# First norm of a transformer layer on eight cores: shift weights stationary by column blocks, rows of the first chunk finished and multiplied block by block, three modulation sums moved

## The chip, the cores and the metric

The kernel runs on the 8 cores of one Trainium2 chip. Every core works on the whole sequence, rotated so that its own 128 tokens come first, and writes its own 128 rows of the result; nothing passes between cores. The metric is the device time of the slowest core, in microseconds. The profile is that of the slowest core of one execution. Engines: PE is TensorE (PEld its weight loads), DVE is VectorE, ACT is ScalarE, POOL is GpSimd, SP is SyncE, which issues nearly all transfers.

## The reference, cut to what matters

```python
m_lat = split(silu(c)     @ w_ada + b_ada, 9)      # shift, scale, gate for each of 3 sub-layers
m_ctx = split(silu(c_ctx) @ w_ada + b_ada, 9)
# first sub-layer; x is 1024 x 1024, ctx is 256 x 1024, w_in is 1024 x 5632, w_out is 2816 x 1024
h = rmsnorm(x, g_pre) * (1 + scale) + shift        # the first norm
a, b = split(h @ w_in, 2)
x = x + 0.5 * gate * rmsnorm((silu(a) * b) @ w_out, g_post)
# then the same for ctx, token mixing (attention and gated linear attention), and a second FFN
```

All in float32. The change is about `shift` and `scale` of the first norm, the norm of the first 512 tokens, and where the vectors of the later sub-layers are computed.

## The kernel before

**Layout.** Activations lie transposed: the 1024 features are eight block rows (k = 0 to 7) of 128 partitions, tokens run along the free axis. There are three chunks: q = 0 the first 512 tokens, q = 1 the 256 context tokens, q = 2 the second 512. Each float32 operand of a product is split in two fp32r parts, high (ScalarE, `n1_high`, `s_high`) and low (VectorE, `n1_low`, `s_low`), and a product is three matmuls (`split3`, lines 59 to 63): high by high, high by low, low by high. So a block row k of a chunk enters a product when both its parts are there.

**Modulation.** The nine modulation vectors come in two ways. The shift of the first norm is a product on TensorE: `shift_tensor` (L336) takes two columns, silu(c) and silu(c_ctx), as stationary operand and moves the eight row blocks of the weights past them (512 columns at a time); ScalarE copies the two rows of 1024 (L349), TensorE turns them back into columns by eight transposes (L344), VectorE adds the bias (L353). All others are sums on VectorE (L358): one instruction multiplies a 128 x 1024 tile of transposed weights by the spread-out silu vector and sums along the free axis. The 16 of the scale of the first norm (8 blocks, latent and context) are made at the start (`ada_a_pair`) and end in `ada_a_finish`; the other 80, "units", are spread over the first FFN, one at a time: `ada_load(n)` on SP loads a tile once unit n - 1 is done, `ada_unit(n)` on VectorE uses it.

**The start.** SP issues in the order of L2841 ff.: four weight tiles of the scale and four of the shift in turn, two more of the scale, x of q = 0, constants, two more of the scale, four of the shift, the first FFN weights, the context, FFN weights, x of q = 2. TensorE: the conditioning vectors spread (L325), half of the shift, the sums of squares of q = 0 (`n1_sum`, L626, a matmul with ones), the rest of the shift, the turns, then products. VectorE: all 16 sums, the gains, `n1_scale` for six rows, the shift's add, then lows.

**First products** (`first_tensor`). `plain_rows(((0, 0), (0, 1)), 0)` multiplies two output tiles of q = 0, row by row as they come; the sums of squares of q = 1 and 2 are put between the rows of the third tile; then the context and the second half. The root of q = 2 (`n1_rooted`, L632) leads a chain of splits on ScalarE and VectorE; `b_lo_s` counts the lows, and SP's first `ada_load` waits for the last of them.

**The loop of the first FFN.** 22 passes n, the first two in plain form, the others of seven products (Strassen form, twelve matmuls of 512 columns each) and two context products (24 of 256), in the order p0 p1 p2 c0 p3 p4 p5 p6 c1 on TensorE. VectorE's order in a pass is written out (`first_vector`, L1090 ff.): s_low 3, 4, unit(0), c11, s_low 5, 6, unit(1), s_low 7, four sums for the next pass's weights, s_low of the next pass 0, unit(2), u2, u4, c12, next s_low 1, (odd passes: a turn), u3, c22, unit(3), next s_low 2, c21, and in odd passes the context product and three turns. Even passes hold the silu half, odd ones the other, with more work on VectorE. TensorE's product p_i waits for s_low i of its pass. In the last pass (21), y_low(0) and y_low(1), the lows of the first two slices of the FFN's second product, stand in the same order; y_low(2) and (3) follow the loop, then the last unit and the gains, then the other slices. SP's order follows the same pattern (`first_sync`), with the y loads among the stores of u.

## Time and profile before

| | |
|---|---|
| median of 3 runs | 1302.83 us (1300.37 to 1309.0) |
| profiled execution, time | 1308.38 us |
| its span, slowest core (0) | 1306.6 us |
| its fastest core (5) | 1293.3 us |
| PE busy | 1255.3 us, 96% |
| PE weight loads busy | 1037.3 us, 79% |
| DVE busy | 911.2 us, 70% |
| ACT busy | 541.4 us, 41% |
| DMA, mean | 188 GB/s |
| chain that ended last | PE 77%, DVE 11%, DMA 6%, ACT 3% |

Busy times are sums over the span; matmuls overlap their neighbours, so a busy PE isn't necessarily at its peak. A group's line names the line of the kernel, engine, operation, what is written and read, the count, then busy time and mean ns. In a timeline the first two numbers are start and duration in us, and the bracket behind a row is the idle time before it and what ended it. A row of a stage gives its limits and length in us, then the busy time of PE, PEld, DVE, ACT and POOL, each with its count, the granted TensorE clock as a share of full speed, the busy share of the transfer engines and GB/s. The distance between starts is what a matmul costs in a row of them.

### The profile page before, as it was taken

To read this page: it belongs to the slowest core of one execution; us is meant where nothing else is said; L and a number is where in the kernel's file an instruction comes from. 1 tells how busy PE (TensorE), PEld (TensorE's weight loads), DVE (VectorE), ACT (ScalarE), POOL (GpSimd) and SP (SyncE) were. 2 spreads that over 40 slices of the span, in tenths; PEclk is the share of its full clock that TensorE was granted. 3 is DMA by queue.
4 is the path that set the end of the run, shared out by engine and by line. 5 is a ranking of instruction groups with operands and counts; after the bars stand their busy time and mean duration, and the time that the engine had idled before them with its cause. 6 is when DMAs were issued, how large, how long until landed. Compare 5 with 4: busy or idle time off the path is not lost.

```text
span 1306.6 us, 17156 instructions; the slowest of 8 cores (1293.3 to 1306.6 us)
## 1 busy us (share of the span) xinstructions
PE 1255.3 (96%) x6333; PEld 1037.3 (79%) x6333; DVE 911.2 (70%) x1358; ACT 541.4 (41%) x851; POOL 241.9 (19%) x363
## 2 busy tenths in 40 slices
PE   5999999999999999999899999999989999996998
PEld 1578888888888888888788888889778887685886
DVE  4668586887787888888756565788773342647886
ACT  2465222223222222222355454465454334446674
POOL 0025234333333433343300020000002100000000
PEclk9988888999999999999899999999999999997999
DMA  8701865756767656766889775488521000258792
GB/s 278 247 25 52 246 205 167 252 176 212 227 204 225 226 197 215 229 206 206 249 268 298 234 235 176 150 253 259 162 81 49 2 17 1 80 211 289 257 338 97
DMA packets 94133, 245.04 MB, mean 188 GB/s; under 512 B 11457, under 2 KB 25185, under 8 KB 91105
## 3 DMA queue, kind: packets, MB, share of 16 engines
q1 hardware_dynamic: 86306, 220.86, 52.8%
q0 software_dynamic: 7744, 23.08, 5.6%
q8 instruction: 51, 0.84, 0.3%
q14 instruction: 32, 0.26, 0.1%
HBM read 205.87 MB, written 38.03 MB: 187 GB/s over the span
## 4 chain that ended last, share of the span: by engine, by line
PE 77%; DVE 11%; DMA 6%; ACT 3%; issue 3%; SPq 1%; DVEq 0%; ACTq 0%
PE bank L61 23%; PE bank L63 22%; PE bank L62 22%; DMA ada_w<-in_w_ada 4%; PE bank L626 2%; DMA x<-in_x_t 2%; PE bank L2000 1%; DVE ada_w L358 1%; PE bank L2019 1%; DVE s_lo L731 1%; PE bank L466 1%; PE bank L1902 1%; DVE b_lo L689 1%; PE bank L2008 1%; PE bank L1933 1%
## 5 line engine op out<-in xcount | busy, mean ns | idle before, releaser
L61 PE MATMUL bank<-b_hi,s_hi 128*128 128x512 f32 x624 | 253.2, 406 | 4.4 <-DVE s_lo L731 2.5
L62 PE MATMUL bank<-b_lo,s_hi 128*128 128x512 f32 x624 | 249.5, 400 | 0.0
L63 PE MATMUL bank<-b_hi,s_lo 128*128 128x512 f32 x624 | 249.1, 399 | 0.0
L61 PEld LDWEIGHTS bank<-b_hi,s_hi 128*128 128x128 f32 x624 | 121.7, 195 | 31.1 <-DVE s_lo L731 6.2
L63 PEld LDWEIGHTS bank<-b_hi,s_lo 128*128 128x128 f32 x624 | 121.5, 195 | 25.6
L62 PEld LDWEIGHTS bank<-b_lo,s_hi 128*128 128x128 f32 x624 | 121.7, 195 | 24.6 <-issue 1.5
L61 PE MATMUL bank<-yu_hi,yw_hi 128*128 128x512 f32 x308 | 121.9, 396 | 5.7 <-DVE yu_lo L1288 5.6
L358 DVE CUSTOM_DVE_ANT_0 ada_w<-ada_w,cond_context 128x1024 f32<-128x1024 f32 x80 | 99.1, 1239 | 34.0 <-DMA ada_w<-in_w_ada 33.5
L62 PE MATMUL bank<-yu_lo,yw_hi 128*128 128x512 f32 x308 | 120.9, 392 | 0.0
L63 PE MATMUL bank<-yu_hi,yw_lo 128*128 128x512 f32 x308 | 120.8, 392 | 0.0
L904 POOL DMA_DIRECT2D w2s<-in_f_out x88 | 62.2, 711 | 236.6 <-DMA w_s<-w2s 154.5
L61 PE MATMUL bank<-bc_hi,s_hi 128*128 128x256 f32 x352 | 101.6, 289 | 0.0
L63 PE MATMUL bank<-bc_hi,s_lo 128*128 128x256 f32 x352 | 101.3, 288 | 0.0
L62 PE MATMUL bank<-bc_lo,s_hi 128*128 128x256 f32 x352 | 101.3, 288 | 0.0
L1285 DVE TENSOR_TENSOR yw_lo<-yw_raw,yw_hi 128x512 fp32r<-128x512 f32 x77 | 54.7, 711 | 59.8 <-ACT yw_hi L1273 59.7
L726 ACT ACTIVATE s_hi<-comb 128x512 fp32r<-128x512 f32 x80 | 47.9, 623 | 114.5 <-PE bank L63 114.5
L731 DVE TENSOR_TENSOR s_lo<-comb,s_hi 128x512 fp32r<-128x512 f32 x80 | 55.1, 709 | 55.3 <-ACT s_hi L726 55.3
L941 ACT ACTIVATE v<-v 128x512 f32<-128x512 f32 x40 | 25.3, 632 | 158.2 <-DVE v L1002 158.2
L1273 ACT ACTIVATE yw_hi<-yw_raw 128x512 fp32r<-128x512 f32 x77 | 48.4, 629 | 75.6 <-DMA yw_raw<-in_f_out 44.7
L61 PEld LDWEIGHTS bank<-yu_hi,yw_hi 128*128 128x128 f32 x308 | 58.5, 190 | 19.4 <-DVE yw_lo L1285 6.8
L2444 DVE TENSOR_TENSOR g_lo<-g_raw,g_hi 128x2048 fp32r<-128x2048 f32 (+1 forms) x42 | 72.2, 1778 | 1.2 <-ACT g_hi L2134 1.1
L726 ACT ACTIVATE s_hi<-w_raw 128x512 fp32r<-128x512 f32 x88 | 52.2, 622 | 49.8 <-PE bank L63 49.8
(344 smaller groups left out, 2785.4 us busy)
## 6 DMA issues: line engine op xcount, KB each, us to landing
ada_w<-in_w_ada SPq DMA_DIRECT2D x80, 512.0 KB, 4.3
w_raw<-in_f_in SPq DMA_DIRECT2D x44, 512.0 KB, 6.7
g_raw<-in_f_in SPq DMA_DIRECT2D x11, 2048.0 KB, 13.5
yu_raw<-u_op SPq DMA_DIRECT2D x77, 256.0 KB, 4.6
w2s<-in_f_out POOLq DMA_DIRECT2D x88, 128.0 KB, 4.0
w_s<-w2s POOLq DMA_DIRECT2D x44, 256.0 KB, 3.7
u_op<-v SPq DMA_DIRECT2D x44, 256.0 KB, 4.4
yw_raw<-w_s SPq DMA_DIRECT2D x44, 256.0 KB, 3.7
```

Source lines behind the costliest of these rows:

```text
L61: pe.matmul(acc, w[0], x[0], start=start, stop=False)
L62: pe.matmul(acc, w[0], x[1], start=False, stop=False)
L63: return pe.matmul(acc, w[1], x[0], start=False, stop=stop)
L358: dve.tensor_tensor_reduce(out=junk, in0=w, in1=by, scale=1.0, scalar=0.0, op0=ALU.mult, op1=ALU.add, accum_out=out).then_inc(ada_mul, 1)
L626: pe.matmul(acc, ones[:, :], n1_sq[:, i % 4, 0:acc.shape[-1]], start=k == 0, stop=k == DK - 1)\
L726: act.activation(s_hi[slot(g)][:, :, :], s_source(n, e), ACT.Copy).then_inc(s_hi_s, 1)
L731: dve.tensor_tensor(s_lo[slot(g)][:, :, :], s_source(n, e), s_hi[slot(g)][:, :, :].bitcast(F32), ALU.subtract)\
L904: pool.dma_start(w2s[:, a], f1_out[2 * p + a].rearrange("p (h m) -> p h m", h=2)[:, :, x * P:(x + 1) * P])\
L941: act.activation(v_block(b), v_block(b), ACT.Silu).then_inc(silu_s, 1)
L1273: act.activation(yw_hi[t][:, :], yw_raw[t][:, :], ACT.Copy).then_inc(s_hi_s, 1)
L1285: dve.tensor_tensor(yw_lo[t][:, :], yw_raw[t][:, :], yw_hi[t][:, :].bitcast(F32), ALU.subtract)\
L2444: return dve.tensor_tensor(dst, src, hi.bitcast(F32), ALU.subtract)
```

## The change

Four things. (1) The shift weights are loaded as four blocks of 256 output columns and are the stationary operand; the two silu columns move. The result is already in columns: copy, rows and turns go. Each block feeds two rows k, so the shift is added in four steps (`shift_vector(p)`). (2) The rows of q = 0 are finished in pairs: scale sums of the latent stream first (`A_ORDER`, `latent_gains`), scale, shift, split, and TensorE multiplies rows 0 to 3, then does block 2, rows 4 and 5, block 3, rows 6 and 7. The sums of squares of q = 1 and 2 stand in front of and behind the third tile's rows instead of between them. (3) SP's order: two tiles of the scale, then x of q = 0 at once, then the rest; x of q = 2 waits for shift block 1. (4) Units: passes 10, 12 and 14 get a fifth slot at their end, slots 2 and 3 of the last pass and the unit behind the loop are gone, so the 80th unit and the gains stand at slot 1 of the last pass.

```diff
-        shift_w = [put(f"shift_w{k}", [P, D], F32, at=kb((48 if k < 4 else 164) + 4 * k)) for k in range(DK)]
-        shift_rows = put("shift_rows", [2, D], F32, at=kb(16))
-        ada_a_w = [put(f"ada_a_w{k}", [P, D], F32, at=kb((32, 36, 40, 44, 0, 4, 140, 144)[k])) for k in range(DK)]
+        cond_col = put("cond_col", [P, DK, 2], F32, at=kb(92))
+        PARTS = DK // 2
+        shift_w = [put(f"shift_w{p}", [P, DK, 2 * P], F32, at=kb((156, 172, 180, 188)[p])) for p in range(PARTS)]
+        ada_a_w = [put(f"ada_a_w{k}", [P, D], F32, at=kb(32 + 4 * k)) for k in range(DK)]
...
+        def shift_load(sp, p):
+            sp.dma_start(shift_w[p][:, :, :], w_shift[:, :, 2 * p * P:2 * (p + 1) * P].rearrange("k p m -> p k m"))\
+                .then_inc(shift_in[p], 16)
...
-        UNIT_SLOTS = [(n, i) for n in range(2, FJ) for i in range(4) if (n, i) != (8, 0)]
+        UNIT_SLOTS = [(n, i) for n in range(2, FJ) for i in range(5 if n in (10, 12, 14) else 4)
+                      if (n, i) not in ((8, 0), (FJ - 1, 2), (FJ - 1, 3))]
...
+        def shift_columns(p):
+
+            return bank[:, 3 + p % 2, 4 * p:4 * p + 4]
+
+        def shift_tensor(pe, p):
+            if p == 0:
                 pe.wait_ge(cond_silu, 1)
-            for k in part:
-                pe.wait_ge(shift_in[k // 2], 32)
-                for i in range(2):
-                    last = pe.matmul(bank[0:2, 2 + i, :], cond_col[:, k], shift_w[k][:, i * BANK:(i + 1) * BANK],
-                                     start=(k == 0), stop=(k == DK - 1))
-                last.then_inc(shift_mm, 1)
-
-        def shift_turn(pe):
-            pe.wait_ge(shift_out, 1)
-            pe.wait_ge(consts_in, CONSTS)
-            for k in range(DK):
-                last = pe.transpose(bank[:, 1, 2 * k:2 * k + 2], shift_rows[:, k * P:(k + 1) * P], ident[0:2, 0:2])
+            if p >= 2:
+                pe.wait_ge(shift_done, p - 1)
+            pe.wait_ge(shift_in[p], 16)
+            for j in range(2):
+                for k in range(DK):
+                    last = pe.matmul(shift_columns(p)[:, 2 * j:2 * j + 2], shift_w[p][:, k, j * P:(j + 1) * P],
+                                     cond_col[:, k], start=(k == 0), stop=(k == DK - 1))
             last.then_inc(shift_mm, 1)
 
-        def shift_scalar(act):
-            act.wait_ge(shift_mm, DK)
-            act.activation(shift_rows[:, :], flat(bank[0:2, 2:4]), ACT.Copy).then_inc(shift_out, 1)
-
-        def shift_vector(dve):
-            dve.wait_ge(shift_mm, DK + 1)
-            dve.tensor_tensor(mods[:, 0], bank[:, 1, 0:2 * DK].rearrange("p (k c) -> p k c", c=2), bada_sb[:, 0],
-                              ALU.add).then_inc(gains_done, 1)
-            dve.wait_ge(gains_done, 2)
+        def shift_vector(dve, p):
+            dve.wait_ge(shift_mm, p + 1)
+            dve.tensor_tensor(mods[:, 0, 2 * p:2 * p + 2], shift_columns(p).rearrange("p (k c) -> p k c", c=2),
+                              bada_sb[:, 0, 2 * p:2 * p + 2], ALU.add).then_inc(shift_done, 1)
...
+        A_ORDER = ((0, 0), (1, 0), (0, 1), (1, 1), (2, 0), (3, 0), (2, 1), (3, 1), (4, 0), (5, 0), (6, 0), (7, 0),
+                   (4, 1), (5, 1), (6, 1), (7, 1))
+
+        def ada_a_sum(dve, k, c):
+
+            at = A_ORDER.index((k, c))
+            dve.wait_ge(cond_silu, 3 + 2 * c)
             dve.wait_ge(ada_a_in[k // 2], 32)
-            for c in range(2):
-                if k == 0:
-                    dve.wait_ge(cond_silu, 3 + 2 * c)
-                for i in range(2):
-                    done = 2 * k + 2 * c + i
-                    if done >= 2:
-                        dve.wait_ge(ada_mul, done - 1)
-                    modulation(dve, mods[:, 1, k + i, c:c + 1], ada_a_w[k + i][:, :], cond_all[c][:, :], ada_a_junk[:, i])
+            before = [i for i, x in enumerate(A_ORDER[:at]) if (x[0] == k if c else x[0] == k - 2 and x[1] == 0)]
+            if before:
+                dve.wait_ge(ada_mul, before[-1] + 1)
+            modulation(dve, mods[:, 1, k, c:c + 1], ada_a_w[k][:, :], cond_all[c][:, :],
+                       ada_a_w[k][:, :] if c else ada_a_junk[:, k % 2])
+
+        def latent_gains(dve, k0, k1):
+
+            if k0 == 0:
+                dve.wait_ge(mods_in, 32)
+            dve.wait_ge(ada_mul, A_ORDER.index((k1 - 1, 0)) + 1)
+            link(dve, "dve", dve.tensor_tensor(mods[:, 1, k0:k1, 0:1], mods[:, 1, k0:k1, 0:1], bada_sb[:, 1, k0:k1, 0:1],
+                                               ALU.add))
+            link(dve, "dve", dve.scalar_tensor_tensor(out=gain_pre[:, 0, k0:k1, 0:1], in0=mods[:, 1, k0:k1, 0:1],
+                                                      scalar=1.0, in1=pre_sb[:, 0, k0:k1, 0:1], op0=ALU.add,
+                                                      op1=ALU.mult))
...
+            if q == 2:
+                sp.wait_ge(shift_mm, 2)
...
-            if q == 0 and k == 0:
-                act.wait_ge(gains_done, 2)
+            if q == 0 and k % 2 == 0:
+                act.wait_ge(shift_done, k // 2 + 1)
...
-            def context_sums(k):
-                if k == DK - 2:
-                    for j in range(4):
-                        n1_sum(pe, 1, j)
-
-            def later_sums(k):
-                if k < 2:
-                    n1_sum(pe, 1, 4 + 2 * k)
-                    n1_sum(pe, 1, 5 + 2 * k)
-                else:
-                    n1_sum(pe, 2, k - 2)
-
-            plain_rows(pe, ((0, 0), (0, 1)), 0, beside=context_sums)
-            plain_rows(pe, ((1, 0),), 0, beside=later_sums)
-            n1_sum(pe, 2, 6)
-            n1_sum(pe, 2, 7)
+            def shifts(k):
+                if k in (3, 5):
+                    shift_tensor(pe, (k + 1) // 2)
+
+            plain_rows(pe, ((0, 0), (0, 1)), 0, beside=shifts)
+            for k in range(DK):
+                n1_sum(pe, 1, k)
+            plain_rows(pe, ((1, 0),), 0)
+            for k in range(DK):
+                n1_sum(pe, 2, k)
+            pe.wait_ge(consts_in, 32)
...
-                    if UNIT_AT.get((n, i), LAST_UNIT) < LAST_UNIT:
+                    if (n, i) in UNIT_AT:
...
+                unit(4)
             y_low(dve, 2)
             y_low(dve, 3)
             u_low(dve, H - 1)
-            ada_unit(dve, LAST_UNIT)
...
-            for k in range(4):
-                ada_a_load(sp, k)
-                if k % 2:
-                    shift_load(sp, k - 1)
-                    shift_load(sp, k)
-            ada_a_load(sp, 4)
-            ada_a_load(sp, 5)
+            ada_a_load(sp, 0)
+            ada_a_load(sp, 1)
             x_load(sp, 0)
-            for t, src in ((bada_sb, b_ada), (pre_sb, pre), (post_sb, post), (const_sb, consts_d)):
-                sp.dma_start(t[:], src).then_inc(consts_in, 16)
-            ada_a_load(sp, 6)
-            ada_a_load(sp, 7)
-            for k in range(4, DK):
-                shift_load(sp, k)
+            ada_a_load(sp, 2)
+            ada_a_load(sp, 3)
+            for t, src in ((bada_sb, b_ada), (pre_sb, pre)):
+                sp.dma_start(t[:], src).then_inc(mods_in, 16)
+            shift_load(sp, 0)
             w1_load(sp, 0)
+            shift_load(sp, 1)
+            for p in (2, 3):
+                ada_a_load(sp, 2 * p)
+                ada_a_load(sp, 2 * p + 1)
+                shift_load(sp, p)
             x_load(sp, 1)
             w1_load(sp, 1)
+            for t, src in ((post_sb, post), (const_sb, consts_d)):
+                sp.dma_start(t[:], src).then_inc(consts_in, 16)
             x_load(sp, 2)
             first_sync(sp)
...
-            shift_tensor(pe, range(4))
             for k in range(DK):
                 n1_sum(pe, 0, k)
-            shift_tensor(pe, range(4, DK))
-            shift_turn(pe)
+            shift_tensor(pe, 0)
+            shift_tensor(pe, 1)
             first_tensor(pe)
             second_tensor(pe)
 
         @block.vector
         def _(dve):
-            for k in range(0, DK, 2):
-                ada_a_pair(dve, k)
-            ada_a_finish(dve)
-            for k in range(6):
+            for k, c in A_ORDER[:8]:
+                ada_a_sum(dve, k, c)
+            latent_gains(dve, 0, 4)
+            for k in range(4):
                 n1_scale(dve, 0, k)
-            shift_vector(dve)
-            for k in range(DK):
-                if k < 4:
-                    s_low(dve, 0, (0, 2, 1, 3)[k])
-                n1_low(dve, 0, k)
-                if 3 <= k < 5:
-                    n1_scale(dve, 0, k + 3)
+            shift_vector(dve, 0)
+            s_low(dve, 0, 0)
+            n1_low(dve, 0, 0)
+            s_low(dve, 0, 2)
+            n1_low(dve, 0, 1)
+            shift_vector(dve, 1)
+            s_low(dve, 0, 1)
+            n1_low(dve, 0, 2)
+            n1_low(dve, 0, 3)
+            s_low(dve, 0, 3)
+            for p in (2, 3):
+                for k in (2 * p, 2 * p + 1):
+                    ada_a_sum(dve, k, 0)
+                latent_gains(dve, 2 * p, 2 * p + 2)
+                for k in (2 * p, 2 * p + 1):
+                    n1_scale(dve, 0, k)
+                shift_vector(dve, p)
+                for k in (2 * p, 2 * p + 1):
+                    n1_low(dve, 0, k)
+            for k in (4, 5, 6):
+                ada_a_sum(dve, k, 1)
             s_low(dve, 1, 0)
+            ada_a_sum(dve, 7, 1)
             s_low(dve, 1, 1)
+            context_gains(dve)
             for q in (1, 2):
                 for i in range(DK + 2):
                     if i >= 2:
```

## Rows read from the trace of the kernel before

**Rows 1.** spans and mean granted TensorE clock of the cores

```profile
core 0: 1306.6 us, clock 0.964
...
core 2: 1298.8 us, clock 0.984
```

**Rows 2.** stages, core 0 then 2: busy by engine (count), PEclk, DMA share, GB/s

```profile
60.00:100.00 40.00, 40.00 (x162) 30.96 (x161) 21.31 (x34) 24.48 (x41) 11.15 (x14) 0.81 0.07 20
...
60.00:100.00 40.00, 40.00 (x196) 31.58 (x195) 21.60 (x35) 26.20 (x45) 11.74 (x14) 1.00 0.08 24
```

**Rows 3.** chain of waits to the first product: start, us, what

```profile
8.54 20.71 DMA x<-in_x_t
...
29.95 9.31 PE bank L626 x16
39.26 6.97 PE bank L336 x16
...
49.88 0.47 PE bank L61
```

**Rows 4.** timeline of the start, VectorE, ScalarE

```profile
9.42 1.23 DVE L358 CUSTOM_DVE_ANT_0 ada_a_junk<-ada_a_w,cond_latent 128x1024 f32<-128x1024 f32 x1 [9.42 <-DMA ada_a_w<-in_w_ada]
...
48.02 0.17 DVE L353 TENSOR_TENSOR mods<-bank,bada_sb 128x16 f32<-128x16 f32 x1 [3.19 <-PE bank L344]
...
81.13 0.69 ACT L632 ACTIVATE n_r<-bank,eps 128x512 f32<-128x512 f32 x1 [4.28 <-PE bank L626]
```

**Rows 5.** stages of the start, core 0; columns as in rows 2

```profile
33.00:38.00 5.00, 5.00 (x11) 2.06 (x11) 4.54 (x7) 1.89 (x3) 0.00 (x0) 0.86 0.99 347
...
48.00:53.00 5.00, 3.12 (x14) 2.60 (x15) 4.89 (x9) 5.00 (x10) 0.00 (x0) 1.00 0.96 290
```

**Rows 6.** small matmuls: eight turns, eight of one column, 36 of 128 columns

```profile
47.32 0.57 PEld L344 LDWEIGHTS bank<-const_sb,shift_rows 2*128 2x128 f32 x8 [2.04 <-ACT shift_rows L349]
...
1089.76 0.54 PEld L1921 LDWEIGHTS bank<-ones,gla_tf 128*64 128x64 f32 x8
...
L2019 PE MATMUL bank<-p_t,kv_t 128*128 128x128 f32 x36 | 4.3, 275 | 0.0
...
L626 PEld LDWEIGHTS bank<-n_sq,ones x48: 190/221/338, 29.9 to 79.9; 128*128 128x128 f32 x48
```

**Rows 7.** chain of waits, products and sums of squares

```profile
50.34 0.23 PE bank L62
...
60.35 0.26 PE bank L63
...
70.59 1.05 PE bank L626 x2
```

**Rows 8.** end of the first FFN: timeline, chain of waits, stage

```profile
631.83 1.23 DVE L358 CUSTOM_DVE_ANT_0 ada_w<-ada_w,cond_context 128x1024 f32<-128x1024 f32 x1 [3.64 <-DMA ada_w<-in_w_ada]
...
636.80 0.40 PE L61 MATMUL bank<-yu_hi,yw_hi 128*128 128x512 f32 x1
...
646.42 0.77 PE L61 MATMUL bank<-yu_hi,yw_hi 128*128 128x512 f32 x1 [3.59 <-DVE yu_lo L1288]
...
651.46 0.43 PE bank L63
...
645.00:650.00 5.00, 3.58 (x9) 2.87 (x10) 5.00 (x8) 1.06 (x3) 3.44 (x4) 0.54 0.92 323
```

**Rows 9.** timeline of passes 10, 11 and 15

```profile
366.96 1.23 DVE L358 CUSTOM_DVE_ANT_0 ada_w<-ada_w,cond_context 128x1024 f32<-128x1024 f32 x1 [1.77 <-DMA ada_w<-in_w_ada]
...
376.87 1.21 DVE L358 CUSTOM_DVE_ANT_0 ada_w<-ada_w,cond_context 128x1024 f32<-128x1024 f32 x1
...
382.38 1.23 DVE L358 CUSTOM_DVE_ANT_0 ada_w<-ada_w,cond_context 128x1024 f32<-128x1024 f32 x1 [0.35 <-DMA ada_w<-in_w_ada]
...
471.11 0.28 PE L61 MATMUL bank<-bc_hi,s_hi 128*128 128x256 f32 x1
...
474.91 0.69 DVE L731 TENSOR_TENSOR s_lo<-comb,s_hi 128x512 fp32r<-128x512 f32 x1 [2.52 <-ACT s_hi L726]
```

54 lines of the change are left out of this document (23 added, 31 removed).

## The prediction

> **What bounds the kernel now.** I read the list of cores first. Nothing is exchanged between the cores, so the time is that of the slowest, core 0, with a span of 1306.6 us; core 2 is at 1298.8 [rows 1], the fastest at 1293.3. The execution took 1308.38 us, so 1.8 us lie outside the span. The median shown is 1302.83, which is 5.55 less than this execution.
>
> Second view, the stages: on core 0 TensorE is busy without a gap from the first product at 49.88 us to beyond 100 us, and again in the stages behind it. Its granted clock is 0.81 there, on core 2 it is 1.00 [rows 2]. So on core 0 a product stage is paid in TensorE time, and what reaches the end is (a) an earlier first product, (b) less TensorE work behind it, (c) a stall taken away later.
>
> Third view, the chain of waits up to the first product [rows 3]: x lands at 29.25, eight sums of squares and then sixteen shift matmuls hold TensorE to 46.2, ScalarE copies two rows, TensorE turns them, and the first matmul starts at 49.88. VectorE waits for the transfers of its modulation weights in the same stretch.
>
> Fourth view, the waits of TensorE between 600 and 672 us: one stall of 3.6 us, until VectorE has made the low part of the third output slice, and behind it matmuls at half speed [rows 8].
>
> **When data lands in the new order.** Transfers are full from 5 to 50 us, so landing goes by MiB queued. In the trace 1 MiB has landed at 9.42, and 7 at 29.25 [rows 3, 4]; 19.8 us for 6 MiB, hence t = 6.0 + 3.3 per MiB. The new queue has 3 MiB up to x: about 16. Modulation weights 2, 3: 19; block 0 of the shift (5.1 MiB): 23; the first w1 tiles: 26; block 1: 29.5; weights 4, 5: 33; block 2: 36; weights 6, 7: 39; block 3: 43; context: 46; w1: 49; second half of x (15.3): 56.5. The shift weights now move in pieces of 1 KB, as the context does already. The stage of 48 to 53, with the context behind or in flight, gives 290 GB/s against 347 [rows 5]; four such MiB cost up to 2 us more by the end, none before block 1 by more than 0.5. No step below is closer than that to its data but block 1.
>
> **Cost of a shift block.** Before, the shift was 32 matmul passes with two columns stationary and 512 moving: 9.5 + 7.0 us, of which the last 7.0 on the path, then copy, eight turns and the start-up, 46.2 to 49.88 [rows 3]. Now each of four blocks has 16 fp32 matmuls, thus 32 passes, each loading 128 columns and moving two. No row has that. From below: the eight turns load 128 columns in one pass and move two, 0.57/8 = 0.071 us each. The nearest in kind, fp32 with one moving column but 64 stationary ones, 0.54/8 = 0.068. From above: 128 columns loaded and 128 moved in fp32, 4.3/36 = 0.12; and with no overlap of load and matmul one load's 0.19 (the shortest load of a sum of squares) [rows 6]. If 64 columns cost what 128 do in a single pass, fp32 loads take twice the time per column, and 128 of them land at 0.12. I take 0.12: 3.8 us a block, 4.7 at a granted clock of 0.81. Ends: 0.071 gives 2.3, 0.19 gives 6.1; over four blocks -7 to +10 us.
>
> The Trainium skill (TensorE: Matmul & The Clock Gate, LDWEIGHTS) has a load cost its columns over 1.2 GHz, 107 ns for 128, whatever the rows; as an estimate that makes a block 3.4 us instead of 3.8, all four about 1.5 us less. No run here has yet shown it for this form.
>
> **The new start, step by step.** Squares and sums last 10.05 us from x's landing to the root (29.25 to 39.30, just behind the last sum's end) [rows 3]; TensorE idles about 5 us before them again, so they run half cold again: root at 26.1, rstd at 27.5. VectorE has the first four weights' sums by then (from 19, four of 1.15: 23.7). Block 0: 26.1 to 29.9. Block 1: 30 to 33.8. High and low parts of rows 0 and 1 are made meanwhile. First product at 33.8, 16 us earlier. That is not the gain, since the rest of the shift now interrupts the products:
> - rows 0 to 3, six matmuls each at 0.23, later 0.263: 5.7 us, 39.5
> - block 2 at clock 0.81: 4.7, 44.3; from VectorE's shift add to the product it took 48.02 to 49.88, 1.9 us [rows 3, 4]: 46.2
> - rows 4, 5: 12 at 0.263 = 3.2: 49.4; block 3: 54.1; 1.9 again: 56.0; rows 6, 7: 59.2
> - context sums 8 x 0.525 = 4.2; the third tile's rows 24 x 0.263 = 6.3; sums of the second half 8 x 1.05 = 8.4: 78.1.
> (0.23, 0.263, 0.525 a context sum, which is half as wide, and 1.05 a full one from [rows 7].) Before, the same point, the root of the second half, is at 81.13 [rows 4]. **First term: -3.0 us.** ScalarE and VectorE follow: VectorE comes to the context at 65, eight pairs of some 0.9 end by 73, and ScalarE starts the second half's squares at 68, both ahead of TensorE's need. The edits on SP hide too: the wait of the last x load is over at 33.8 and its data, due 56.5, is used at 68; the constants land at 50 and are first wanted behind 63. With that cover gone each would cost its lateness, 1 to 2 us. Everything behind (SP's modulation loads wait for the last low part, at 127.97) hangs on the same root and moves with it.
>
> **The moved modulation units: what is taken off the end.** The last three of the 80 sums leave the end of the first FFN (two in its last pass, one behind the loop) and go to the ends of passes 10, 12 and 14. In the last pass VectorE waits 3.64 us for the weights of the first, to 631.83, and only then makes u2; the second costs 1.15; then come turns and the lows of slice 2, ready at 646.27 [rows 8]. TensorE could have used them at 642.7, and 0.4 sooner without a short wait for c22. The fifth product, which u2 needs, is done at 628.5: the context product ends at 636.8, less its 24 matmuls at 0.12 and two products of twelve at 0.228 [rows 8]. Without the units, but with the gains (1.1) now at 626.3, I get u2 at 629.4; VectorE's own row of work behind it (0.6 to 0.7 each) puts the lows of slice 2 at 642.1. TensorE runs on at 642.3 instead of 646.42: 4.1. Behind the stall the granted clock reads 0.54 and 13 matmuls take 0.427 against 0.23: 2.6. **Second term: -6.7 us.** The next slices' loads sit on SP behind the stores of the same turns, so they come sooner too.
>
> **What the three cost where they go.** Each stands at the end of an even pass and is followed on VectorE by everything of the odd one; its weights are only asked for when the sum before it is done, and so are the next ones. Weights asked for at 361.15, behind the sum before, came at 366.96 (5.8); those of 378.02 at 382.38 (4.4); those of 373.46 by 376.87 (3.4 or less) [rows 9]. With 4.1 and 1.15 for the sum: pass 14's fourth sum ends at 465.39, the added one at 470.7, the next at 476.0 instead of 470.98, 5.0 late. VectorE's waits in pass 15 (2.52 and 0.34) take some of it back: 3.8 late at the second, 3.3 at the third and fourth. The lows behind it for TensorE's third product of pass 16 are then at 494.7 instead of 491.4; TensorE wants them near 493.3 (it starts pass 15's first context product at 471.11; from there two context products of 2.88 and six others of 2.74 are 22.2) [rows 9]: a stall of 1.4. Pass 13 has the same waits: 1.3. Pass 11 has 0.61 and 0.35 instead, so about 2.8. **Third term: +5.5 us.** Ends: nothing, if the weights come in about 2.5; with 5.8 each time, some 3 more in each pass, +14.
>
> **Sum.** 1306.6 - 3.0 - 6.7 + 5.5 = 1302.4 of span, 1304.2 with what lies outside. Against the median: 1302.83 - 4.2 = 1298.6.
>
> **Rivals.**
> 1. *The weight loads let the clock fall (slower).* A block holds TensorE with 32 loads and hardly a column moved. After idle time, behind the late stall, the granted clock is 0.54 [rows 8], on average of its two levels, 1.2 and 2.4 GHz. If a block counts as idle, block 1 takes 7.7 instead of 3.8 (+3.9), blocks 2 and 3 add 3.0 each, and the dense matmuls behind three of them start at half speed, 2.6 each: together 3.9 + 6.0 + 7.8 = 17.7. For: each block from 2 on is followed by a true wait of 1.9. Against: the turns at 47.3 kept their 0.071. Time: 1316. It decides from 4.2 lost, which is one block and one start.
> 2. *The end of the FFN gives nothing (slower),* since the slices' transfers are late next: 1298.6 + 6.7 = 1305. For: between 650 and 655 the transfers are full. Against: those of slices 2 to 4 had landed by 645.
> 3. *The added sums are hidden,* weights coming in under 3 us: 1298.6 - 5.5 = 1293. For: the one case of 3.4 or less.
> 4. *The added sums cost all of their upper end:* 1298.6 + 8.5 = 1307.
> 5. *The limit at 0.81 behaves otherwise (faster).* Core 2 is granted 1.00 where core 0 is held at 0.81, and ends 7.8 us earlier [rows 1, 2]. Should the new start leave the slowest core less throttled, 8 fall away: 1291. For: it is no part of the program. Against: half the cores had it.
>
> **Chances.** A gain or loss under 1% is about what measurement can't tell from no change; the bounds are 1289.8 and 1315.9. The forecast, 1294 to 1303: 0.42. Rival 1: 0.10, half of it softer. Rival 2: 0.09. Rival 3: 0.18. Rival 4: 0.08. Rival 5: 0.13. Faster by over 1%: rival 5 with the better part of its cases and a tail of rival 3, 0.15. Slower by over 1%: the hard half of rival 1, 0.05. Within: 0.80. Likeliest 1299. The range takes in rivals 2 to 5 but for their far ends, 1288 to 1308; the forecast's own is 1294 to 1303.
>
> **What would show it.** The first product at 33 to 35 us; a shift block of 3.6 to 4.8 us; two gaps of about 2 us in TensorE behind blocks 2 and 3; the root of the second half at 76 to 79; no TensorE gap above 1 us between 630 and 660 and a granted clock near 1 there; TensorE waits of 1 to 3 us on low parts at the end of passes 11, 13 and 15 and nowhere else in the loop. A granted clock of 0.5 between 30 and 60 us speaks for rival 1, one of 1.00 on all cores from 60 to 200 for rival 2. Wrong it would be, too, if x didn't land by 17.

## The result, and the profile after

The changed kernel took 1313.28 us (median of 10 runs, 1308.17 to 1354.8), the kernel before 1306.3 beside it. The ratio is 1.0064, 95% interval 1.0049 to 1.008: about 8 us slower, where 4.2 us faster was predicted. It is within 1%, but outside the range of 1288 to 1308, on the side of rival 1. The ratio leaves out the runs in which one half of the chip was held at a lower clock, the medians take them in.

The profiled execution took 1314.68 us. The cores' list of the changed kernel shows what had been the other way round in [rows 1]: no core is held below the others, and still all are late.

```profile
core 2: 1304.2 us, clock 0.982
core 3: 1312.9 us, clock 0.982
die 0 (median of its cores): 1304.1 us, clock 0.982
die 1 (median of its cores): 1304.3 us, clock 0.982
```

TensorE's timeline on core 3, the slowest, from the sums of squares to the third tile (it answers to [rows 3]):

```profile
26.46 1.88 PE L637 MATMUL bank<-n_sq,ones 128*128 128x512 f32 x4
28.18 11.55 PE L342 MATMUL bank<-cond_col,shift_w 128*128 128x2 f32 x64
39.59 0.77 PE L61 MATMUL bank<-b_hi,s_hi 128*128 128x512 f32 x1
40.16 0.63 PE L62 MATMUL bank<-b_lo,s_hi 128*128 128x512 f32 x1
...
44.77 0.39 PE L62 MATMUL bank<-b_lo,s_hi 128*128 128x512 f32 x1
...
47.27 3.63 PE L342 MATMUL bank<-cond_col,shift_w 128*128 128x2 f32 x32
52.79 0.76 PE L61 MATMUL bank<-b_hi,s_hi 128*128 128x512 f32 x1 [1.89 <-DVE b_lo L664]
53.35 0.63 PE L62 MATMUL bank<-b_lo,s_hi 128*128 128x512 f32 x1
...
57.93 3.83 PE L342 MATMUL bank<-cond_col,shift_w 128*128 128x2 f32 x32
63.56 0.79 PE L61 MATMUL bank<-b_hi,s_hi 128*128 128x512 f32 x1 [1.80 <-DVE b_lo L664]
```

L342 is the shift. Blocks 2 and 3 take 3.63 and 3.83 us, as forecast; blocks 0 and 1 take 11.55 together. They don't share it evenly: on the four cores where a short wait parts the two in the timeline (0, 2, 4 and 7), block 0 takes 3.63 us and block 1 5.7 to 7.0. The first products behind block 1, 2 and 3 are slow, 0.63 us a record instead of 0.39, and start 0.43 us apart instead of 0.23. The stages of core 3 say why (time, TensorE busy, granted clock, transfers; first three short stages, then the long ones):

```profile
28.00:30.00 2.00, 2.00 (x19) 1.00 1.00 307
30.00:32.00 2.00, 2.00 (x14) 0.62 0.96 289
32.00:34.00 2.00, 2.00 (x11) 0.50 1.01 302
28.00:40.00 12.00, 12.00 (x66) 0.60 0.98 297
40.00:50.00 10.00, 10.00 (x50) 0.79 1.01 302
50.00:60.00 10.00, 8.11 (x41) 0.66 0.98 294
60.00:70.00 10.00, 8.20 (x34) 0.66 0.10 42
70.00:80.00 10.00, 9.78 (x39) 1.00 0.01 2
```

TensorE is busy from 28 to 50 us without a gap. Most of block 0 runs at full clock; between 30 and 31 us the clock falls to the lower of its two levels (1.2 and 2.4 GHz), and there it stays through block 1 and ten products, to 44 us. The root of the second half comes at 85.47 on this core (82.81 on core 2) instead of 78.1.

Further on, TensorE's waits between 100 and 660 us, its stages between 380 and 530, and VectorE's waits between 400 and 500 us, all of core 3, and last VectorE's waits in the same stretch of the kernel before, core 2:

```profile
PE bank L61 <- DVE s_lo L742: 17.9, 17, 3.1
PE bank L61 <- DVE yu_lo L1295: 1.2, 1, 1.2
```

```profile
380.00:430.00 50.00, 47.09 (x250) 1.00 0.69 217
430.00:480.00 50.00, 47.61 (x251) 1.00 0.67 226
480.00:530.00 50.00, 47.10 (x242) 1.00 0.71 220
```

```profile
DVE ada_w L352 <- DMA ada_w<-in_w_ada: 18.4, 10, 3.3
DVE s_lo L742 <- ACT s_hi L737: 2.4, 2, 1.2
```

```profile
DVE ada_w L358 <- DMA ada_w<-in_w_ada: 8.0, 9, 2.9
DVE s_lo L731 <- ACT s_hi L726: 6.9, 6, 1.7
```

The stall at the end of the first FFN is 1.2 us instead of 3.6 [rows 8]. But TensorE now waits 17.9 us for low parts of w1 (8.4 on cores 2 and 3 of the kernel before), and VectorE waits 18.4 us in 100 for the modulation weights where it waited 8.0. Its waits for ScalarE fell by 4.5 us, less than half of what those for the weights grew by. In the chain that ended last, the ada_w transfers went from 4% to 12% of the span:

```profile
PE 53%; DVE 24%; DMA 14%; issue 5%; ACT 3%; DVEq 0%; SPq 0%; ACTq 0%
```

**A ledger from four marks.** Busy shares can't be added up to a time, since a matmul overlaps its neighbours. I therefore take the starts of four of TensorE's own steps, the first context product (tile bc_hi), the second context product of passes 11 and 17, and the first product of the second stage (tile yw_hi), and then the end. The first and the fourth can be read from the views of these tiles, as first starts; here core 3 of the changed kernel, and below core 2 of the kernel before:

```profile
L61 PE MATMUL bank<-bc_hi,s_hi x352: 277/283/682, 84.9 to 646.4; 128*128 128x256 f32 x176
L61 PE MATMUL bank<-yu_hi,yw_hi x308: 387/389/799, 646.7 to 860.5; 128*128 128x512 f32 x154
```

```profile
L61 PE MATMUL bank<-bc_hi,s_hi x352: 277/283/681, 78.9 to 627.4; 128*128 128x256 f32 x176
L61 PE MATMUL bank<-yu_hi,yw_hi x308: 387/389/799, 627.8 to 847.3; 128*128 128x512 f32 x154
```

Means over the cores that kept their clock (mean granted clock of at least 0.979; cores 2 to 5 before, all eight after), us:

| stretch | before | after | difference |
|---|---|---|---|
| up to the first context product | 79.2 | 83.7 | +4.5 |
| from there to pass 11 | 295.0 | 293.6 | -1.4 |
| pass 11 to pass 17 | 149.8 | 160.1 | +10.3 |
| pass 17 to the second stage | 102.2 | 102.9 | +0.7 |
| second stage to the end | 670.1 | 664.7 | -5.4 |
| end | 1296.3 | 1304.9 | +8.6 |

Two losses, one at the start and one where the three sums were added, and one gain, at the end of the first FFN. Of the 4.5 us lost at the start, 1.4 have come back by pass 11. The last row of differences is 0.1 off their sum by rounding.

The experiments ran in groups, each beside the kernel before, and chips and moments differ in the clock that they grant over the whole loop (0.98, 0.965, 0.955 or about 0.91 on a core, the kernel before too). At 0.91 a pass of products takes longer (161 us from pass 11 to 17 without an added sum, against 149), so that waits of the same length in VectorE are covered. Prices are therefore compared on cores of about the same granted clock, and, where it can be done, in the same group.

### The profile page after: what moved, and what is told of

Same layout as the page of the kernel before. It is cut to its first block, busy times and chain, and to the rows that moved or that the text cites. A ratio compares the mean times of both kernels' runs of the same rounds, so it can differ in the third digit from the quotient of the medians.

```text
span 1312.9 us, 17352 instructions; the slowest of 8 cores (1298.9 to 1312.9 us)
## 1 busy us (share of the span) xinstructions
PE 1247.1 (95%) x6421; PEld 1036.8 (79%) x6421; DVE 916.7 (70%) x1367; ACT 540.9 (41%) x850; POOL 241.4 (18%) x363
## 4 chain that ended last, share of the span: by engine, by line
PE 53%; DVE 24%; DMA 14%; issue 5%; ACT 3%; DVEq 0%; SPq 0%; ACTq 0%
PE bank L61 14%; PE bank L62 14%; PE bank L63 14%; DMA ada_w<-in_w_ada 12%; DVE ada_w L352 5%; DVE s_lo L742 4%; DVE comb L727 3%; DVE u_f L1008 3%; PE bank L342 1%; PE bank L637 1%; PE bank L2007 1%; DMA x<-in_x_t 1%; PE bank L2026 1%; PE bank L475 1%; DVE u_f L866 1%
## 5 line engine op out<-in xcount | busy, mean ns | idle before, releaser
L61 PE MATMUL bank<-b_hi,s_hi 128*128 128x512 f32 x624 | 249.8, 400 | 21.6 <-DVE s_lo L742 17.2
L62 PE MATMUL bank<-b_lo,s_hi 128*128 128x512 f32 x624 | 246.0, 394 | 0.0
L63 PE MATMUL bank<-b_hi,s_lo 128*128 128x512 f32 x624 | 245.2, 393 | 0.0
L61 PEld LDWEIGHTS bank<-b_hi,s_hi 128*128 128x128 f32 x624 | 118.9, 191 | 55.2 <-DVE s_lo L742 27.6
L63 PEld LDWEIGHTS bank<-b_hi,s_lo 128*128 128x128 f32 x624 | 118.7, 190 | 25.8
L2451 DVE TENSOR_TENSOR g_lo<-g_raw,g_hi 128x2048 fp32r<-128x2048 f32 (+1 forms) x42 | 72.2, 1777 | 1.2 <-ACT g_hi L2141 1.1
L742 DVE TENSOR_TENSOR s_lo<-w_raw,s_hi 128x512 fp32r<-128x512 f32 x88 | 64.6, 735 | 8.7 <-ACT s_hi L737 8.7
```

The costliest lines, as they stand in the source:

```text
L61: pe.matmul(acc, w[0], x[0], start=start, stop=False)
L62: pe.matmul(acc, w[0], x[1], start=False, stop=False)
L63: return pe.matmul(acc, w[1], x[0], start=False, stop=stop)
L742: dve.tensor_tensor(s_lo[slot(g)][:, :, :], s_source(n, e), s_hi[slot(g)][:, :, :].bitcast(F32), ALU.subtract)\
L2451: return dve.tensor_tensor(dst, src, hi.bitcast(F32), ALU.subtract)
```

## Experiments on the two causes

Theory A: the start costs because the clock falls during the weight loads. Theory B: the added sums cost more than the end gives. The first four kernels ran at a granted clock of about 0.91 on one die and 0.955 on the other.

**Undo the units.** The changed start, with the slots of before:

```diff
-        UNIT_SLOTS = [(n, i) for n in range(2, FJ) for i in range(5 if n in (10, 12, 14) else 4)
-                      if (n, i) not in ((8, 0), (FJ - 1, 2), (FJ - 1, 3))]
+        UNIT_SLOTS = [(n, i) for n in range(2, FJ) for i in range(4) if (n, i) != (8, 0)]
...
             u_low(dve, H - 1)
+            ada_unit(dve, LAST_UNIT)
```

> The changed kernel with the modulation sums' slots of before: four in each pass, none added in passes 10, 12 and 14, and the last three back in pass 15 and behind the loop. The start is the changed one. Theory A (the changed start is what costs: the weight loads with two moving columns leave TensorE at half clock, so that the root of the third column group comes at 85 where it came at 81, and the dense products begin cold): the slots are a small gain or a small loss, so this kernel stays 6 to 12 us above the kernel before, about 1312 to 1318; the end-of-FFN stall of 3 to 4 us is back, and passes 11, 13 and 15 have TensorE busy for 48.5 of 50 us or more. Theory B (the three added sums are what costs, 6 to 8 us in passes 11, 13 and 15, against about 5 regained at the end of the first FFN): this kernel is within 3 us of the kernel before.

(The "pass 15" that gets sums back is a slip: it is the last pass, 21.) 1362.49 us against 1359.23 of the kernel before: 3.3 above it, which neither theory had said (6 to 12, or within 3). On the die at 0.955 the first context product is at 83.4 us, passes 11 to 17 take 154.4 and the second stage 681.9.

**The units alone.** The same edit the other way, in the kernel before.

> The kernel before with one part of the change alone: the modulation sums' slots of the changed kernel (three added ones, in passes 10, 12 and 14, none in the last two places of pass 15 and none behind the loop). The start is that of before. Theory A (the start costs, the slots about break even): within 3 us of the kernel before. Theory B (the added sums cost more than the end of the FFN regains): 2 to 6 us slower than the kernel before. The prediction's own terms (5.5 of cost, 6.7 of gain) would make it 1.2 us faster.

1356.84 us against 1359.23, 2.4 faster. First context product 77.4; passes 11 to 17 take 159.2, so 4.8 more than with the old slots; the second stage 677.0, so 4.9 less. At this clock the two cancel, as theory A had it; for a core at full clock this says nothing yet.

**Added sums and loads shrunk.**

```diff
-            sp.dma_start(ada_w[:, :], w_ada[UNITS[n][0] - DK]).then_inc(ada_in, 16)
+            w = 8 if n in ADDED else D
+            sp.dma_start(ada_w[:, 0:w], w_ada[UNITS[n][0] - DK][:, 0:w]).then_inc(ada_in, 16)
...
+            modulation(dve, mods[:, m, k, c:c + 1], ada_w[:, 0:w], cond_one[:, 0:w], ada_w[:, 0:w])
```

> The changed kernel whose three added sums and their loads take 8 of 1024 columns each; those three modulation columns are therefore not the reference's. All else is as in the changed kernel. It prices the added sums: theory B (they cost 6 to 8 us of TensorE idle in passes 11, 13 and 15) says 6 to 8 us faster than the changed kernel and none of the short busy times there (48.5 of 50 us or more instead of 47). The prediction's upper end would be 14. Theory A, by which the loss lies at the start, says 0 to 3 us faster, and the root of the third column group at 85 as in the changed kernel.

Median 1357.75 us. Passes 11 to 17 take 153.8 us on the cores near 0.955, where the full sums take 159.2 and the old slots 154.4. So at this clock the added sums cost about 5 us, and without their size nothing. The changed kernel itself did not run in this group.

**128 moving columns.** The same two columns are read 64 times over; of the results the first two are used.

```diff
+        WIDE = 128
...
-                                     cond_col[:, k], start=(k == 0), stop=(k == DK - 1))
+                                     cond_col[:, k:k + 1, :].broadcast_to((P, WIDE // 2, 2)), start=(k == 0), stop=(k == DK - 1))
```

> The changed kernel with 128 moving columns in the shift matmuls instead of 2: the same two columns read 64 times over, of whose results the first two are used. If a block is bound by its weight loads (0.12 us a pass), the 128 columns cost nothing or little more. Theory A (two moving columns leave TensorE almost without work, so the granted clock falls in the blocks): the clock between 30 and 40 us is near 1.0 instead of 0.52, blocks 0 and 1 take 4 us each instead of 5.7, the first products take 0.23 to 0.27 each instead of 0.43, the root of the third column group comes 5 to 7 us earlier (at 79 to 81), and the kernel is 4 to 8 us faster than the changed one. Rival (the clock falls because TensorE stands idle between the last sum of squares and the first product, or because a weight-load stream counts for nothing whatever it multiplies): the clock there stays near 0.5 and the time is the changed kernel's within 2 us, or longer by the wider matmuls.

1353.09 us, 9.4 less than the kernel with the old slots (which differs from it in the slots too; at this clock they cancel) and 6.1 less than the kernel before. The root of the second half is at 74.92 on core 2, 7.1 earlier than 82.06 in the first experiment and earlier than the 79 to 81 expected. The stages of core 2, 28 to 60 us:

```profile
28.00:40.00 12.00, 12.00 (x77) 0.86 0.98 296
40.00:50.00 10.00, 8.11 (x54) 0.98 0.98 305
50.00:60.00 10.00, 8.21 (x52) 1.00 0.94 299
```

The rival, that a stream of weight loads counts for nothing whatever it multiplies, has fallen: the same number of loads, 64 times the columns, and the clock stays up. Its other half, that TensorE stands idle in front of the first product, is answered by core 3 of the changed kernel, where the clock falls without any idle time there. Theory A stands; widths between 2 and 128 were not tried.

**Sum or load?** What is it in an added unit that costs? Theory C is a chain through the one buffer ada_w, theory D VectorE's own time.

> The changed kernel whose three added sums read 8 of 1024 columns each, while their loads keep the full 512 KB; those three modulation columns are not the reference's. It tells apart two reasons for the waits of passes 11, 13 and 15. Theory C (a chain through the one buffer ada_w: a load takes 4.1 us to land, its sum 1.2, and only then may the next load start; nine units of 5.4 us fill 49 of the 50 us of two passes, so whatever is late stays late): the load is most of a link, so most of the cost stays, VectorE still waits for the ada_w loads for more than 10 us between 400 and 500 us, and TensorE is busy for 47.5 to 48.8 of each 50 us in 380 to 530. Theory D (VectorE's own time: three sums of 1.2 us before the low parts of the next pass): nothing is left of it, TensorE is busy for 49.8 or more of 50 us, as it was with both the load and the sum small.

> The changed kernel whose three added loads bring 8 of 1024 columns each, while their sums keep all 1024; those three modulation columns are not the reference's. Theory C (the chain load, sum, load through one buffer): a link with a small load is 2 to 3 us shorter, so most of the cost goes, TensorE is busy for 49.3 or more of each 50 us in 380 to 530 and the waits for ada_w fall to the 5 to 7 us per 100 us of the kernel before. Theory D (VectorE's time): the sums are all there, so the cost stays, 47 to 48 of 50 us.

The kernel with the loads small has a ratio of 1.0113 (1.0055 to 1.0171) to the kernel before; the one with the sums small was at 1326.68 us in its profiled execution. Stages of core 2 with the sums small, and below with the loads small:

```profile
380.00:430.00 50.00, 47.63 (x248) 1.00 0.65 209
430.00:480.00 50.00, 45.92 (x245) 1.00 0.69 219
480.00:530.00 50.00, 46.76 (x248) 1.00 0.67 209
```

```profile
380.00:430.00 50.00, 49.58 (x264) 1.00 0.64 208
430.00:480.00 50.00, 49.14 (x260) 1.00 0.64 205
480.00:530.00 50.00, 47.77 (x248) 1.00 0.69 219
```

By the marks, passes 11 to 17 take 159.4 us with the sums small (cores 2, 3, 6 and 7) and 157.5 with the loads small, against 160.1 in the changed kernel and 149.2 with no added unit (next experiment). The cores scatter, 156.8 to 162.2 with the sums small and 153.8 to 160.9 with the loads small, where the core 2 shown has the least; a mean is known to about 1 us. Theory D has fallen: without VectorE's work 10.2 of 10.9 us are still there. Theory C agrees with VectorE's waits for ada_w between 400 and 500 us on core 2, 20.3 us with the sums small and 12.7 with the loads small, but its forecast for the small load, that most of the cost goes, was a miss: 2.6 of 10.9 go. Its sum, nine links in two passes against 50 us, is no full account, then. What the two edits leave alone is the place: one more wait for a transfer in VectorE's queue at the end of the even pass, and the next load asked for only behind it. With the loads small, core 2 shows the wait moving on to that next load, which is full size; the added sum and the next one:

```profile
359.52 1.23 DVE L354 CUSTOM_DVE_ANT_0 ada_w<-ada_w,cond_context 128x1024 f32<-128x1024 f32 x1 [1.02 <-DMA ada_w<-in_w_ada]
365.37 1.23 DVE L354 CUSTOM_DVE_ANT_0 ada_w<-ada_w,cond_context 128x1024 f32<-128x1024 f32 x1 [3.40 <-DMA ada_w<-in_w_ada]
```

That the place is the rest was not tried by itself, and stays open: with both load and sum small the place was there too and cost nothing, though only at a clock of 0.955.

**The sums in the second stage.** The last three sums go where VectorE is idle a third of the time (12.2 us busy of 20 between 650 and 670 us on core 3 of the changed kernel).

```diff
+            for n, u in enumerate(LATE):
+                at(30 + 5 * n, ("aul", u))
+                at(34 + 5 * n, ("au", u))
```

> The changed kernel with the three last modulation sums moved to the middle of the first FFN's second stage (steps 34, 39 and 44 of its products, each load four steps ahead), none added in passes 10, 12 and 14 and none behind the loop. If the waits of passes 11, 13 and 15 come from the added units alone and VectorE's idle third between 650 and 770 us hides them there, TensorE is busy for 49.8 or more of each 50 us in 380 to 530, the end of the first FFN keeps what the change gave it, and the kernel is 6 to 8 us faster than the changed one: level with the kernel before or up to 2 us faster. If the added sums only give back what is lost elsewhere, it is within 2 us of the changed kernel.

Median 1304.58 us, ratio to the kernel before 0.999 (0.9948 to 1.0031). Core 2's stages:

```profile
380.00:430.00 50.00, 50.00 (x267) 1.00 0.71 219
430.00:480.00 50.00, 50.00 (x267) 1.00 0.64 208
480.00:530.00 50.00, 49.89 (x266) 1.00 0.70 216
```

Passes 11 to 17 take 149.2 us, and the second stage 664.1, with three sums more in it. On cores that keep their clock the mean span is 1293.6, 11.1 below the changed kernel (which ran in another group) where 6 to 8 were expected, and 1.9 below the kernel before in this one.

**Both.** The last three sums in the second stage, and 128 columns.

> The same three sums in the second stage, and 128 moving columns in the shift matmuls instead of 2. By theory A (the clock falls because two moving columns give TensorE next to nothing to do) and theory C together both losses of the change are gone and both gains stay: 5 us at the start, 5 to 6 at the end of the first FFN, so 8 to 11 us faster than the kernel before (ratio 0.992 to 0.994). If the wider matmuls cost at the start what the clock gives back, it stands where the run with the moved sums alone stands.

Median 1306.03 us, ratio 0.9948 (0.9906 to 0.9989). Between 28 and 40 us the granted clock is 1.00 on all eight cores (0.58 to 0.72 in the changed kernel). TensorE on core 2, the only core whose clock is 1.00 in every stage from 28 to 70 us:

```profile
26.39 3.73 PE L346 MATMUL bank<-cond_col,shift_w 128*128 128x128 f32 x32
31.91 3.84 PE L346 MATMUL bank<-cond_col,shift_w 128*128 128x128 f32 x32 [1.78 <-DMA shift_w<-in_w_shift]
35.50 0.48 PE L61 MATMUL bank<-b_hi,s_hi 128*128 128x512 f32 x1
35.82 0.39 PE L62 MATMUL bank<-b_lo,s_hi 128*128 128x512 f32 x1
...
41.06 3.73 PE L346 MATMUL bank<-cond_col,shift_w 128*128 128x128 f32 x32
46.68 0.47 PE L61 MATMUL bank<-b_hi,s_hi 128*128 128x512 f32 x1 [1.89 <-DVE b_lo L668]
```

A block with 128 columns costs 3.73 us where one with 2 costs 3.63 at full clock: the 126 extra columns add 0.1 us, so a block is bound by its loads. The first product comes at 35.5 although block 1's weights now land 1.8 us late, and the root of the second half at 74.88. The products behind a block run at 0.39 from the second on. The waits of 1.8 to 1.9 us in front of block 1 and behind blocks 2 and 3 leave this core's clock alone. The other seven cores lose part of it later, down to 0.83 to 0.86 in at least one stage of 10 us between 40 and 70 us, so the columns cure the first fall and not every one.

**Three prices, and blocks 2 and 3 earlier.** The kernel before with only the moved sums, the changed kernel once more, the changed kernel with only the 128 columns, and the last kernel with blocks 2 and 3 issued one step of the rows earlier:

```diff
-                if k in (3, 5):
-                    shift_tensor(pe, (k + 1) // 2)
+                if k in (2, 4):
+                    shift_tensor(pe, k // 2 + 1)
```

> The kernel before, start and all, with its last three modulation sums (two in pass 15, one behind the loop) moved to the middle of the first FFN's second stage. It shows what the end of the first FFN is worth alone, with no sum added anywhere in the loop: the prediction's second term says 6.7 us, the marks of the runs so far say 5 to 6. Against the changed kernel with the same three sums in the second stage it prices the start alone: theory A says that this kernel is 3 to 5 us faster than that one on cores that keep their clock, and 3 to 5 us slower than the one with 128 moving columns. If it is not faster than the kernel before, the stall at the end of the first FFN was covered by something else.

> The changed kernel once more, unedited, on the same chip and against the same runs as its neighbours: 1.005 to 1.008 of the kernel before, and the blocks of weight loads again at a granted clock near 0.5.

> The kernel with 128 moving columns and the three last sums in the second stage, and blocks 2 and 3 of the shift issued one step of the rows earlier (behind steps 2 and 4 instead of 3 and 5, counted as the loop variable: 2 and 4 for 3 and 5), so that six matmuls of 0.23 us run while the shift is added and the low parts of the next rows are made. The two waits of 1.9 us behind the blocks fall to about 0.5 us each, if the weights have landed by then: 2 to 3 us faster than the kernel with the blocks at their places. If the blocks wait for their weights, or the low parts for the modulation sums of their columns, the waits only change their name and the time is the same.

> The changed kernel with 128 moving columns in the shift matmuls and the three added sums where the change put them. Theories A and C are about separate stretches, so their effects should add: 7 to 9 us faster than the changed kernel, level with the kernel before within 3 us, with TensorE busy for 47 to 48.5 of each 50 us in 380 to 530 still. If the earlier start runs into the loop's chain and is lost there, it is less than 5 us faster than the changed kernel.

(For "pass 15" read the last pass again.) These four ran at a granted clock of 0.89 to 0.93 and had medians of 1372.45, 1373.32, 1366.78 and 1371.57 us against 1373.83 of the kernel before. The changed kernel is level with the kernel before there, where 1.005 to 1.008 of it was expected: passes 11 to 17 take TensorE 161.0 us without an added sum and 162.0 with them. The 128 columns alone gained 1.8 us by the medians and 4.0 by the profiled executions' mean span, not the 7 to 9 expected. The marks of the start hold at any clock of the loop: with the blocks earlier the first context product is at 72.2 us, with 128 columns alone at 76.8, in the changed kernel at 82.6. For prices at full clock the three were run again, at 0.91 to 0.92 as it came:

> The kernel before with its last three modulation sums in the first FFN's second stage. On cores that keep their clock: 5 to 6 us faster than the kernel before (the end of the first FFN alone), and 3 to 5 us faster than the changed kernel with the same three sums there (the start's loss). If within 2 us of the kernel before, the second term of the prediction was not there to be had.

> The changed kernel with 128 moving columns in the shift matmuls and the three added sums in passes 10, 12 and 14. If the start's gain passes through the loop: 7 to 9 us faster than the changed kernel, level with the kernel before or up to 2 us faster. If the loop's chain of loads and sums takes it back, less than 4 us faster than the changed kernel.

> 128 moving columns, the three last sums in the second stage, blocks 2 and 3 one step of the rows earlier. The marks of the start came 4 us earlier with it (the context root at 59.4 us on the mean of the cores, after 63.6 with the blocks at their places); if the loop passes that on, this is 13 to 15 us faster than the kernel before (ratio 0.988 to 0.991). If what waits behind the start is bound by loads or by VectorE, it stays at 8 to 11 us.

Ratios to the kernel before (1362.24 us): 0.9987 (0.9973 to 1.0), 0.9958 (0.9943 to 0.9972) and 0.9931 (0.9906 to 0.9955); the last is 9 us, in the lower of the two ranges named for it (13 to 15, or 8 to 11). And once more, on a chip where part of the cores kept their clock:

> The kernel before with its last three modulation sums in the first FFN's second stage, once more. On cores that keep their clock: 5 to 6 us faster than the kernel before; at a granted clock near 0.91 it was 3.7 us faster.

> The changed kernel with 128 moving columns, the three added sums in passes 10, 12 and 14, once more. On cores that keep their clock the added sums cost their 7 to 8 us of waits again, so it is level with the kernel before within 3 us; at a granted clock near 0.91, where TensorE needs longer for a pass than the chain of loads and sums does, it was 7 us faster.

> 128 moving columns, the three last sums in the second stage, blocks 2 and 3 one step of the rows earlier, once more. On cores that keep their clock 13 to 15 us faster than the kernel before if the loop passes the earlier start on; at a granted clock near 0.91 it was 11 us faster.

Ratios to the kernel before (1324.31 us): 0.9915 (0.9866 to 0.9964), 0.993 (0.9893 to 0.9967) and 0.9823 (0.9774 to 0.9873). The profiled execution there of the kernel with 128 columns and the added sums took 157.6 us from pass 11 to 17, so most of their cost is there again (8.4 us over 149.2), and the earlier start is passed on. The waits behind blocks 2 and 3 on core 2 of the last kernel:

```profile
44.60 0.47 PE L61 MATMUL bank<-b_hi,s_hi 128*128 128x512 f32 x1 [0.50 <-DVE b_lo L668]
...
51.60 0.50 PE L61 MATMUL bank<-b_hi,s_hi 128*128 128x512 f32 x1 [0.40 <-DVE b_lo L668]
```

With the waits this short the clock is 1.00 on all eight cores in every stage from 28 to 70 us. The first context product comes at 70.1 us on the mean of the eight, 5.2 earlier than with the blocks at their places (75.3, the changed kernel with 128 columns run beside it). The two waits are only 2.8 us shorter; the rest goes with the clock that seven of its cores lose behind a block. No run parts the two.

**The prices on cores that kept their clock.** Mean span of all cores with a mean granted clock of at least 0.979, over all runs of a kernel. Beside it is the same mean for the kernel before in the same group of runs. For the changed kernel it is the mean of the four such cores of one profiled execution.

| kernel | group | cores counted | mean span, us | kernel before beside it |
|---|---|---|---|---|
| before | 1 and 2 | 190 | 1295.1 | |
| changed | 3 | 76 | 1304.7 | 1296.3 |
| changed, the added sums small | 1 | 14 | 1303.9 | 1295.5 |
| changed, the added loads small | 1 | 28 | 1303.3 | 1295.5 |
| changed, 128 columns | 2 | 71 | 1294.0 | 1294.0 |
| changed, sums in the second stage | 1 | 82 | 1293.6 | 1295.5 |
| before, sums in the second stage | 2 | 26 | 1289.1 | 1294.0 |
| changed, sums in the second stage, 128 columns | 1 | 62 | 1285.7 | 1295.5 |
| the same, blocks 2 and 3 earlier | 2 | 18 | 1279.4 | 1294.0 |

Read as steps, each against the kernel before of its own group: the end of the first FFN gives 4.9 us. With the changed start on top, 1.9 of that are left, so the start costs 3.0. With the added sums in place of the moved ones the changed kernel is 8.4 behind, so they cost 10.3. The 128 columns give 7.9 where the sums are late, both kernels in one group, and 8.4 where they are in the loop. The last step gives 4.8. The standard deviation of one core's span is 3 to 4 us and the kernel before differs by 1.5 between groups 1 and 2, so a step across groups is known to 1 or 2 us, one inside a group better. The last kernel beats both: 14.6 us below the kernel before. The last three forecasts (5 to 6, level, 13 to 15) met 4.9, 0.0 and 14.6. By this measure too the small loads and the small sums give back next to nothing: those kernels are 7.8 and 8.4 behind.

## Why the prediction was wrong, by its steps

- **"Four blocks at 3.8 us" was right, and rival 1 was too cheap at 0.10.** The cost of 0.12 a pass held wherever the clock was up: 3.63 to 3.84 a block. By the Trainium skill (TensorE: Matmul & The Clock Gate, LDWEIGHTS) a load of 128 columns takes 107 ns, which makes a block 3.4 us as an estimate. The trace has 3.63/32 = 113 ns a pass, midway between that and my 120. But from the end of block 0 on the clock fell, and blocks 0 and 1 took 11.55 together. Rival 1 was named with the right mechanism: its "for" was the wait of 1.9 behind each block, its "against" the eight turns that "kept their 0.071". The turns were 0.57 us in all, the first two blocks are 11.55 in a row, and the one said nothing of the other. Its forecast of 7.7 for block 1 was near: 6.99 on core 0, where the clock is at the lower level for nearly all of it. Its sum was too large, 17.7: on core 3 blocks 2 and 3 stayed at full speed, behind dense products, so the cost fell on the end of block 0, on block 1 and on the first products behind blocks 1, 2 and 3. What the 128 columns gave back, 7.9 us, is its measured price. This is the step that failed: the blocks were priced at the clock of the products around them, and nothing was set down in the sum for the clock that they lose.
- **"x lands at 16": it lands at 18.1** on core 3, so the root of the first part comes at 28.4 instead of 26.1. The prediction had named x landing later than 17 as a sign of being wrong. With the blocks at full clock the sum of the start's later steps made that good: first product 35.5 on core 2 (33.8 forecast, with block 1 1.8 late by its data), root of the second half at 74.9 (78.1 forecast with products at a clock of 0.81). The first term, -3.0, was +4.5: a miss of 7.5, and the clock's 7.9 is all of it. With 128 columns the first context product is at 76.2 us (six cores that kept their clock, sums in the second stage), 3.0 before the kernel before. That this meets the forecast is in part luck: a late x and the wait for block 1 are made up by products at 0.23 where 0.263 was taken.
- **"Two waits of 1.9 us behind the blocks" were right,** 1.89 and 1.80; they were no need, as the last kernel shows with 0.50 and 0.40. That they also cost clock, even with 128 columns, the prediction did not see.
- **Second term, -6.7: right mechanism, near in size.** Measured -4.9 by spans and -5.4 by the last mark. The stall is 1.2 us on core 3 and 2.4 on core 2 instead of gone.
- **Third term, +5.5: right place, half the size.** Passes 11 to 17 lost 10.3 us by the ledger, and 10.9 against the kernel with the sums moved. The forecast was 2.8 in pass 11 and 1.3 and 1.4 in 13 and 15. Pairs of passes in the changed kernel take 52.9, 53.2 and 54.0 us against 49.7, 49.7 and 49.8 with the sums moved: 3.2, 3.5 and 4.2. The first was nearly well sized, the others were not. The step that failed is that VectorE's waits "take some of it back". They do, its waits for ScalarE fall by 4.5 us in 100, but the sum left out that the units behind the added one wait for their weights as well: the waits for ada_w grow by 10.4, from 8.0 to 18.4. The upper end of the term, +14, held it.
- **The other rivals.** Rival 2 fell: the end of the FFN gave its gain. Rival 4, +14 for the added sums, was nearer to the measured 10.3 to 10.9 than the forecast of 5.5. As for rival 3, the added sums are hidden only where the clock over the loop is low, which is not what rival 3 meant. Rival 5, the limit at 0.81, came true in its condition: no core was held to it in the profiled execution, and the time was slower all the same, so it did not decide.

The terms with their measured sizes, by the marks: +4.5 at the start, of which 1.4 come back, +10.3, +0.7 and -5.4 make +8.7 us. The steps between kernels give +3.0, +10.3 and -4.9, so +8.4; the +10.3 among them is made from the changed kernel's own time, so this sum proves nothing by itself. What is independent is that the marks place the three in three stretches.

## What to carry to other kernels

A stream of tiny matmuls that is bound by loading its weights can slow down itself and the dense ones behind it; if its moving side can be widened for next to nothing, as from 2 columns to 128 here, do it and look at the granted clock of the stage. Before adding a load and a use to a queue that has a single buffer, count the waits it adds at that place in the queue, and don't credit slack found elsewhere; a stretch where the engine waits for others, here the second stage, takes the same work for nothing. And an effect priced at one granted clock may be absent at another: give the clock with the price.

## What the hardware showed that I had not expected

- A busy TensorE can be granted the lower clock. In the stage from 28 to 40 us it was busy for 12.00 of 12.00 us and the granted clock was 0.60; with 128 columns for 2, in the same program, it was 1.00 at the same 12.00 of 12.00 in the last such run (core 2, the row below), and 0.86 in the first, where the products that follow ran 0.263 us apart instead of 0.23.

```profile
28.00:40.00 12.00, 12.00 (x85) 1.00 1.00 295
```

- With 128 columns, waits of 1.8 to 1.9 us behind blocks 2 and 3 went with a clock of 0.83 to 0.86 in at least one stage of 10 us on seven of eight cores, waits of 0.4 to 0.5 us with 1.00 on all eight.
- 126 extra columns hardly show in a load-bound fp32 matmul pass: 3.63 us for 32 passes with 2 columns, 3.73 with 128.
- An added sum of 1.2 us with a load of 4.2 us cost 3.6 us a time at a clock of 0.98, still 3.4 with the sum shrunk to 8 columns and 2.8 with the load shrunk to 8 columns, but nothing (at a clock of 0.955) with both shrunk.
